# A hybrid mLSTM and latent-attention block on eight cores: two program stages joined, one weight stream, plain query panels, gate panels among the steps of the middle

**Profile.** How to read it: one execution, slowest core, us unless ns; L and a number is a source line. 1 busy time by engine, 2 the same in 40 slices (tenths; PEclk the granted TensorE clock), 3 DMA queues, 4 the chain that set the end, 5 groups by cost and what they waited for, 6 DMA issues and landing times. The chain is left out here.

```text
span 450.0 us, 5200 instructions; the slowest of 8 cores (433.8 to 450.0 us)
## 1 busy us (share of the span) xinstructions
PE 391.7 (87%) x1870; PEld 336.1 (75%) x1870; DVE 305.4 (68%) x446; ACT 250.3 (56%) x369; POOL 35.5 (8%) x46
## 2 busy tenths in 40 slices
PE   0546999999999999878688899897959999999993
PEld 0435888899999998656477798785748888888882
DVE  1497979278956888854564334367588888887874
ACT  4475544444632536667586924264548777776661
POOL 0276000000200000000002600000000000000000
PEclk9896888888888888889697999997868888888887
DMA  7979799723998896798300008389657999999801
GB/s 223 328 264 264 218 292 334 237 57 103 240 321 261 237 275 232 214 257 241 111 2 0 1 0 217 158 247 339 167 185 220 322 336 336 314 325 299 272 1 47
DMA packets 26572, 95.64 MB, mean 213 GB/s; under 512 B 2801, under 2 KB 2801, under 8 KB 26546
## 3 DMA queue, kind: packets, MB, share of 16 engines
q1 hardware_dynamic: 26546, 95.31, 68.4%
HBM read 94.77 MB, written 0.52 MB: 212 GB/s over the span
## 5 line engine op out<-in xcount | busy, mean ns | idle before, releaser
L165 ACT ACTIVATE whi<-raw 128x1024 fp32r<-128x1024 f32 (+2 forms) x65 | 67.0, 1038 | 72.8 <-PE ps L189 44.5
L172 DVE TENSOR_TENSOR wlo<-raw,whi 128x1024 fp32r<-128x1024 f32 (+2 forms) x65 | 77.3, 1200 | 35.8 <-ACT whi L165 35.4
L172 DVE TENSOR_TENSOR wlo<-xraw,whi 128x1024 fp32r<-128x1024 f32 x54 | 65.3, 1223 | 14.1 <-ACT whi L165 14.0
L187 PE MATMUL ps<-whi,uhi 128*128 128x296 f32 (+3 forms) x176 | 65.0, 369 | 4.3 <-DVE wlo L172 4.3
L165 ACT ACTIVATE whi<-xraw 128x1024 fp32r<-128x1024 f32 x54 | 56.3, 1057 | 22.3 <-PE ps L189 22.3
L189 PE MATMUL ps<-whi,ulo 128*128 128x296 f32 (+3 forms) x176 | 63.8, 362 | 0.0
L188 PE MATMUL ps<-wlo,uhi 128*128 128x296 f32 (+3 forms) x176 | 63.8, 362 | 0.0
L187 PEld LDWEIGHTS ps<-whi,uhi 128*128 128x128 f32 x176 | 38.2, 217 | 10.0 <-DVE wlo L172 6.6
L187 PE MATMUL ps<-uhi,whi 128*128 128x512 f32 (+1 forms) x96 | 37.8, 394 | 7.0 <-DVE ulo L498 7.0
L187 PE MATMUL ps<-whi,u2hi 128*128 128x512 f32 x88 | 39.8, 453 | 0.4 <-DVE u2lo L1270 0.4
L189 PEld LDWEIGHTS ps<-whi,ulo 128*128 128x128 f32 x176 | 38.3, 218 | 1.8
(11 more groups left out here) (258 smaller groups left out, 695.7 us busy)
## 6 DMA issues: line engine op xcount, KB each, us to landing
raw<-in_panels SPq DMA_DIRECT2D x58, 512.0 KB, 7.0
xraw<-in_panels SPq DMA_DIRECT2D x54, 512.0 KB, 7.8
ada_raw<-in_w_ada SPq DMA_DIRECT2D x16, 1024.0 KB, 7.9
gsig<-in_w_ada SPq DMA_DIRECT2D x8, 1024.0 KB, 8.1
arena<-in_x SPq DMA_DIRECT2D x4, 1024.0 KB, 13.3
raw<-in_panels SPq DMA_DIRECT2D x4, 384.0 KB, 8.4
raw<-in_panels SPq DMA_DIRECT2D x3, 444.0 KB, 12.9
wuq<-in_w_uq SPq DMA_DIRECT2D x1, 768.0 KB
```

What stands on the lines that cost most here:

```text
L165: act.activation(m.whi[:, n % SLOTS, 0:width(n)], raw(m, n), ACT.Copy).then_inc(m.w_hi, 1)
L172: dve.tensor_tensor(m.wlo[:, n % SLOTS, 0:width(n)], raw(m, n), m.whi[:, n % SLOTS, 0:width(n)], ALU.subtract).then_inc(m.w_lo, 1)
L187: pe.matmul(out, lhs[0], rhs[0], start=start, stop=False)
```

**Starting point.**

| what | value |
| --- | --- |
| median of the timed runs | 448.04 us (446.51 to 449.57) |
| profiled execution, its own time | 451.73 us |
| span of its slowest core (core 1) | 450.0 us |
| spans of the eight cores | 433.8 to 450.0 us |
| mean granted clock, core 1 / fastest core | 0.835 / 0.900 |
| TensorE matmul busy | 391.7 us (87%) |
| VectorE busy | 305.4 us (68%) |
| ScalarE busy | 250.3 us (56%) |
| HBM read | 94.77 MB, 212 GB/s over the span |

**Computes.**

```python
ada = jax.nn.silu(c) @ w_ada[l] + b_ada[l]
sh1, sc1, gt1, sh2, sc2, gt2 = [a[:, None, :] for a in jnp.split(ada, 6, axis=-1)]
u = rmsnorm(h, g_mix[l]) * (1.0 + sc1) + sh1
z = u @ w_in[l]
(qm, km, vm, om, ipre, fpre, q_lat, kv_lat, kr_raw, gate_m, gate_a) = split_cols(z, IN_SIZES)
qk = jax.nn.silu(causal_conv(jnp.concatenate([qm, km], axis=-1), conv_w[l], conv_b[l]))
hm = mlstm_chunkwise(qh, kh, vh, log_i, log_f)          # 4 heads of 128
hm = sigmoid(om) * rmsnorm(hm) * g_mhead;  y_m = hm @ w_branch_m[l]
cq = rmsnorm(q_lat, g_q_lat[l]);  ckv = rmsnorm(kv_lat, g_kv_lat[l])
oa = mla_attention(...)                                 # 8 heads over the latent ckv
y_a = oa @ w_branch_a[l]
y = jax.nn.sigmoid(gate_m) * y_m + jax.nn.sigmoid(gate_a) * y_a
h = h + gt1 * (y @ w_out[l])
u2 = rmsnorm(h, g_ffn[l]) * (1.0 + sc2) + sh2
gu = u2 @ w_ffn_in[l]
h = h + gt2 * ((jax.nn.silu(g_) * up) @ w_ffn_out[l])
return rmsnorm(h, g_final)
```

**Patch.**

- The blocks `project` and `mix` become one program: each engine runs the list of the first, then that of the second, and named semaphores order what the block's end ordered before.
- All weights and adaLN pieces come in one stream of loads (`LOADS`) through eight buffers (`raw` and `xp`); for the last gates four, from the branches on twelve. A piece of 128x1024 has a wait of its own.
- c is loaded as one row and spread over the partitions by matmuls; x is transposed as it lands and scaled by the spread row norms when it is copied out of PSUM (`scaled`).
- The panels of queries, query latent and output gate are no longer split: `whole_columns` and its like do one plain f32 matmul with the raw panel and `u_late`. The queries and their latent now come ahead of the values, the output gate behind them.
- The 16 gate panels move from the end of the first part to places among the steps of the second, all through one PSUM bank that is copied out; their sigmoid is taken in the tail.
- The numerators of the mLSTM move ahead of the softmax heads. adaLN dots 28 to 43 run in the middle, 44 to 47 in the tail. Gains `g_q_lat` and `g_kv_lat` are applied as per-partition scales.

```diff
-RAW, XRAW, SLOTS = 4, 8, 4
-
-
-NADA, FIRST, ADA_SLOTS = 24, KT, 3
-
-ADA_BEFORE = {P_V + 1: (11,), P_V + 3: (12,), P_QM: (13,), P_QM + 1: (14,), P_QM + 2: (15, 16), P_QM + 3: (17,),
-              P_QL: (18, 19), P_OM: (20, 21), P_OM + 1: (22, 23)}
+RAW, XP, XRAW, SLOTS = 4, 4, 8, 4
+
+
+NADA = 6 * KT
+
+
+def run(first, n):
+    return tuple(range(first, first + n))
+
+
+def ada(first, n):
+    return run(NPANEL + first, n)
+
+
+LOAD_X = ada(0, 2)
+LOAD_KEYS = (P_KM, *ada(2, 4), P_KM + 1, *ada(6, 4), P_KM + 2, *ada(10, 4), P_KM + 3, *ada(14, 2))
+LOAD_VALUES = (*run(P_LV, 3), *ada(16, 2), P_V, *run(P_QM, 4), *run(P_QL, 2), *ada(18, 4), P_V + 1, P_V + 2, *ada(22, 3), P_V + 3, *ada(25, 3),
+               *run(P_OM, 4), *run(P_G, 4))
+LOAD_GATES = (*run(P_G + 4, 4), *ada(28, 2), *run(P_G + 8, 4), *ada(30, 2))
+LOAD_LAST_GATES = (*run(P_G + 12, 4), *ada(32, 2), *run(P_BM, 2))
+LOAD_BRANCH = (*ada(34, 2), P_BM + 2, *ada(36, 2), P_BM + 3, *ada(38, 6), *run(P_BA, 4))
+LOAD_TAIL = (*ada(44, 4), *run(P_OUT, NPANEL - P_OUT))
+LOADS = ((run(0, RAW + XP), LOAD_X + LOAD_KEYS + LOAD_VALUES + LOAD_GATES), (run(0, RAW), LOAD_LAST_GATES),
+         (run(0, RAW) + run(RAW + XP, XRAW), LOAD_BRANCH + LOAD_TAIL))
...
+def load(sp, m, n):
+
+    slot, _, last = WHERE[n]
+    if last is not None:
+        if whole(last):
+            sp.wait_ge(m.raw_used, last - P_QM + 1)
+        elif last >= NPANEL:
+            sp.wait_ge(m.ada_done, last - NPANEL + 1)
+        else:
+            sp.wait_ge(m.w_lo, nth(last) + 1)
+    src = m.io.w_ada[n - NPANEL] if n >= NPANEL else m.io.panels[n, :, 0:width(n)]
+    sp.dma_start(raw(m, n), src).then_inc(m.raw_landed[slot], 16)
+
+
+def ada_dot(dve, m, i):
+
+    w = raw(m, NPANEL + i)
+    landed(dve, m, NPANEL + i)
+    dve.scalar_tensor_tensor(out=w, in0=w, scalar=1.0, in1=m.csil[:, :], op0=ALU.mult, op1=ALU.mult,
+                             accum_out=m.ada[:, i:i + 1]).then_inc(m.ada_done, 1)
...
+def whole_columns(pe, m, bank, n, k0, kn_, n0, start, stop):
+
+    landed(pe, m, n)
+    w = kn(raw(m, n), kn_)
+    for k in range(kn_):
+        mm = pe.matmul(banks(m, bank, n0), m.u_late[:, k0 + k, CONV:HALO], w[:, k, :], start=start and k == 0, stop=stop and k == kn_ - 1)
+    mm.then_inc(m.raw_used, 1)
...
+        def on_sync(sp):
+            sp.dma_start(csil[0:1, :], io.c).then_inc(c_landed, 16)
+            sp.dma_start(m.ident, io.const[:, K_ID:K_ID + P]).then_inc(const_landed, 16)
             for i in range(4):
+                if i == 3:
+                    for n in LOAD_X:
+                        load(sp, m, n)
                 sp.dma_start(xs[:, 2 * i:2 * i + 2, :], io.x[2 * i * P:(2 * i + 2) * P, :].rearrange("(t p) n -> p t n", p=P)).then_inc(x_landed[i], 16)
-                if i == 0:
-                    sp.dma_start(m.const[:, :], io.const).then_inc(const_landed, 16)
...
+            def spread(i):
+
+                act.wait_ge(rms_spread, i + 1)
+                if i >= 2:
+                    act.wait_ge(xt_scaled, 2 * i - 2)
+                act.activation(sq[:, i % 2, :], banks(m, 6, D)[:, 2 * i * P:2 * (i + 1) * P], ACT.Copy).then_inc(rms_wide, 1)
...
+            squares = (temp[:, 0, :], m.lat[:, :, :].rearrange("p t n -> p (t n)")[:, 0:D])
             for t in range(NC):
                 act.wait_ge(x_landed[t // 2], 16)
                 if t >= 2:
                     act.wait_ge(sq_done, t - 1)
-                elif t:
-                    act.wait_ge(c_sil, 1)
-                act.activation(temp[:, t % 2, :], xs[:, t, :], ACT.Square, accum_out=m.stat[:, t:t + 1]).then_inc(sq_done, 1)
+                act.activation(squares[t % 2], xs[:, t, :], ACT.Square, accum_out=m.stat[:, t:t + 1]).then_inc(sq_done, 1)
+                if t == 0:
+                    act.wait_ge(c_spread, 1)
+                    act.activation(csil[:, :], banks(m, 6, D), ACT.Copy).then_inc(c_ready, 1)
+                elif t % 2 == 0:
+                    spread(t // 2 - 1)
+            split_hi(act, m, P_KM)
+            spread(NC // 2 - 1)
...
+            act.wait_ge(m.raw_used, P_OM - P_QM)
+            act.activation(m.qlat[:, :], banks(m, 2, QR), ACT.Copy).then_inc(m.z_drained, 1)
...
+            high(P_V + 1, 1)
+            act.wait_ge(lat_rms, 1)
+            for t in range(NC):
+                act.activation(m.ckv[:, t, :], m.ckv[:, t, :], ACT.Copy, scale=m.stat[:, 3 * NC + t:3 * NC + t + 1]).then_inc(m.ckv_ready, 1)
             act.wait_ge(ang_ready, 1)
             act.activation(m.cs[:, :, :], ang[:, :, :], ACT.Sin).then_inc(sin_ready, 1)
-            high(P_QM + 2, 1)
-            for t in range(NC):
-                values(t)
-            split_hi(act, m, P_QM + 3)
-            high(P_QL, 2)
-            high(P_OM, 4)
-            high(P_G, 2)
-            act.wait_ge(m.w_used, P_QL + 2)
-            act.activation(m.qlat[:, :], banks(m, 4, QR), ACT.Copy).then_inc(z_drained, 1)
-            act.wait_ge(z_drained, 1)
-            act.wait_ge(lat_sq, NC)
-            act.activation(m.sq[:, 0, :], m.qlat[:, :], ACT.Square, accum_out=m.stat[:, 4 * NC:4 * NC + 1]).then_inc(ql_sq, 1)
-            high(P_G + 2, 2)
-            act.wait_ge(m.w_used, P_OM + 4)
-            act.activation(m.gos[:, :], banks(m, 5), ACT.Sigmoid).then_inc(z_drained, 1)
-            act.wait_ge(ada_done, NADA)
-            for i in range(4):
-                high(P_G + 4 * i + 4, 4 if i < 3 else 0)
-                if i == 2:
-                    act.wait_ge(conv_acc, 5)
-                    act.activation(m.qt[:, :, :], m.qt[:, :, :], ACT.Silu)
-                act.wait_ge(m.w_used, P_G + 4 * i + 4)
-                act.activation(m.gsig[:, i * BANK:(i + 1) * BANK], banks(m, (6 + i) % 8), ACT.Sigmoid).then_inc(z_drained, 1)
-
-        @block.vector
-        def _(dve):
+            high(P_V + 2, 1)
+            act.wait_ge(ql_rms, 1)
+            act.activation(m.qlat[:, :], m.qlat[:, :], ACT.Copy, scale=m.stat[:, 4 * NC + 1:4 * NC + 2]).then_inc(m.qlat_ready, 1)
+            high(P_V + 3, 1)
+            act.wait_ge(conv_acc, 5)
+            act.activation(m.qt[:, :, :], m.qt[:, :, :], ACT.Silu).then_inc(m.qt_ready, 1)
+            high(P_G, 3)
+            for i in range(NC):
+                values(i)
...
-            def normed(t):
-                dve.wait_ge(rms_ready, t // 2 + 1)
-                dve.tensor_scalar(xs[:, t, :], xs[:, t, :], m.stat[:, NC + t:NC + t + 1], None, ALU.mult).then_inc(x_normed, 1)
-
-            def turned(t):
+            def scaled(t):
 
                 dve.wait_ge(x_turned, t + 1)
-                dve.tensor_copy(xs[:, t, :], banks(m, 2 * (t % 3), D)).then_inc(xt_dve, 1)
-
-            for t in range(4):
-                normed(t)
-            turned(0)
-            normed(4)
-            normed(5)
-            turned(1)
-            turned(2)
-            normed(6)
-            normed(7)
-            turned(3)
-            dve.wait_ge(c_sil, 1)
-
-            dve.wait_ge(b_ready, 1)
+                dve.wait_ge(rms_wide, t // 2 + 1)
+                spread = sq[:, t // 2 % 2, t % 2 * P:(t % 2 + 1) * P].unsqueeze(1).broadcast_to([P, KT, P])
+                dve.tensor_tensor(kn(xs[:, t, :], KT), kn(banks(m, 2 * (t % 3), D), KT), spread, ALU.mult).then_inc(xt_scaled, 1)
...
+        def on_pe(pe):
+            pe.wait_ge(ready, 4)
+            pe.wait_ge(c_sil, 1)
+            for half, c in enumerate(HALVES):
+                mm = pe.matmul(banks(m, 6 + half), m.ones[0:1, :], crow[:, c], start=True, stop=True)
+            mm.then_inc(c_spread, 1)
             pe.wait_ge(const_landed, 16)
-            pe.wait_ge(ready, 4)
+
+            def spread_rms(i):
+
+                if i == 0:
+                    pe.wait_ge(c_ready, 1)
+                pe.wait_ge(rms_ready, i + 1)
+                for t in (2 * i, 2 * i + 1):
+                    mm = pe.matmul(banks(m, 6, D)[:, t * P:(t + 1) * P], m.stat[:, NC + t:NC + t + 1].broadcast_to([P, P]), m.ident, start=True, stop=True)
+                mm.then_inc(rms_spread, 1)
 
             def turn(t):
-                pe.wait_ge(x_normed, t + 1)
+                pe.wait_ge(x_landed[t // 2], 16)
                 if t >= 3:
-                    pe.wait_ge(*((xt_dve, t - 2) if t < 7 else (xt_act, 1)))
+                    pe.wait_ge(xt_scaled, t - 2)
...
+            pe.wait_ge(late_ready, 1)
+            for first in range(2):
+                for j in range(4):
+                    landed(pe, m, P_QM + j)
+                    w = kn(raw(m, P_QM + j), 2)
+                    for t in (first, first + 2):
+                        if j == 0 and first == 0:
+                            pe.wait_ge(v0_drained, t // 2 + 1)
+                        for k in range(2):
+                            mm = pe.matmul(banks(m, t // 2)[:, t % 2 * HALO:(t % 2 + 1) * HALO], w[:, k, t * P:(t + 1) * P], u_late[:, 2 * j + k, :],
+                                           start=j + k == 0, stop=j == 3 and k == 1)
+                    if first:
```

(230 more changed lines are left out.)

569 lines of the change are left out of this document (261 added, 308 removed).

**Predicted.** The prediction took TensorE to bound most of the first part and latencies the early middle. Start -9, middle -18 and +10 given back sum to -17 us, from 448 to 431 us, 80% range 417 to 446.

**Effect.** The kernel now needs 7.1% more time.

The changed kernel takes 484.98 us (median, 483.06 to 486.78) against 451.25 us before: a ratio of 1.0714, 95% interval 1.0678 to 1.0750. It is 7% slower. The profiled execution has a span of 482.9 us on its slowest core, core 7, and its eight cores lie between 479.5 and 482.9 us.

A forecast was written before the change was run, and what follows sets the result against it.

The forecast's parts named there:

- 9 us less at the start: Start: transposing x as it lands, with c as one row, removes VectorE passes before the transposes; keys 9 us earlier.
- 18 us less in the middle: First middle part and gates: gate panels moved into TensorE's gaps there take 51 us together instead of 69, 18 us less.
- 10 us given back: Middle and tail: 6 us for a lower clock, 2 us for dots and splits between heads, 2 us in the tail.
- a middle that gains nothing, 459 us: Slower case: in-order ScalarE and VectorE lists stall the chain at every head, tail loads start behind; about 459 us, slower 0.08.
- 6 us there for a clock of 0.81: Middle: kept busy, it may stay at clock 0.81 instead of 1.00, costing its 45 dense microseconds about 6 us.
- 2 us for VectorE's dots and splits: Heads: adaLN dots and splits between the heads on VectorE delay the softmax chain by about 2 us.
- The plain panels: Queries, query latent, output gate: one plain matmul makes queries 3 us faster, the other two about 3 us slower; sum zero.
- The tail: Tail: four adaLN dots and more loads there cost 2 us.

**Why the prediction was wrong.**

The prediction was 431 us in a range of 417 to 446, from 448: 9 us less at the start, 18 us less in the middle by moving the gate panels into TensorE's gaps, 10 us given back. Measured were 485 us against 451 us.

**The main cause, and the step that failed: the middle.** The prediction took 51 us for gates and steps together, for 69 us before; it assumed that a matmul put into a gap of TensorE's list fills that gap. Its 69 us run to 247 us, into the heads' own dense matmuls. Up to the first scores the stage was 59.6 us before, so that the forecast means 42 us; the changed kernel took 75.7 us, 16.1 us more instead of 18 us less. The gates' matmuls need a panel that ScalarE has rounded and VectorE has subtracted, and those two engines work their lists in order as well. There the split of a gate panel stands behind the copy of the step that TensorE does just ahead of that panel. One turn of this, in the timeline of the changed kernel (start us, duration, then the idle time and what ended it):

```profile
234.41 0.60 ACT L827 ACTIVATE xraw<-ps 128x512 f32<-128x512 f32 x1 [6.19 <-PE ps L1095]
234.91 1.26 ACT L841 ACTIVATE xraw<-xraw,a_cols 128x128 f32<-128x128 f32 x4
236.07 1.04 ACT L218 ACTIVATE whi<-raw 128x1024 fp32r<-128x1024 f32 x1
```

VectorE's next line of the same timeline is the rest of that panel:

```profile
237.15 1.51 DVE L225 TENSOR_TENSOR wlo<-raw,whi 128x1024 fp32r<-128x1024 f32 x1 [7.37 <-ACT whi L218]
```

TensorE's line behind it is the first matmul of the panel:

```profile
238.71 0.80 PE L240 MATMUL ps<-whi,uown_hi 128*128 128x512 f32 x1 [4.33 <-DVE wlo L225]
```

And later in TensorE's timeline come the next score matmuls and the first matmul of the next panel:

```profile
241.44 1.91 PE L1095 MATMUL ps<-qt,arena 128*128 128x128 f32 x8
...
247.68 0.80 PE L240 MATMUL ps<-whi,uown_hi 128*128 128x512 f32 x1 [4.34 <-DVE wlo L225]
```

ScalarE waits 6.19 us for the score matmuls, copies them, takes four exponentials and only then rounds panel 14; VectorE waits 7.37 us for that, and TensorE 4.33 us for both. Then it starts over with panel 15, 9.0 us later, where six matmuls in a row were 1.6 us at the clock of the kernel before. The waits for such a rest in this stage are 18.1 us. The Trainium skill, "Perfetto Trace Analysis", section "Tensor Engine Instruction (MATMUL, LD_WEIGHTS)", says that ScalarE and VectorE are strictly first in, first out; the timeline agrees: panel 14, whose load was issued before 207 us, was rounded at 236.07 us, right behind the copy and the exponentials ahead of it.

The clock fell with the waits: 0.64 and 0.53 in the stretches from 228 to 252 us, where TensorE waited 4.3 us at a time, and 0.87 to 1.00 in the same stage once the waits were gone. How the loss divides between the waits and the lower clock was not taken apart. The Trainium skill, "TensorE: Matmul & The Clock Gate", section "HAM oscillation — how this bites in real kernels", tells that waits between groups of matmuls throttle the array's clock; these rows agree.

The run that changed only places in ScalarE's and VectorE's lists (the splits up to four panels ahead, with four dots and two copies of gate sums) shows it: the stage took 46.0 to 47.1 us on two cores, 29 us less, and the kernel 450.45 us beside 447.51 us before. On one and the same chip the stage took 68.6 to 76.5 us over eight cores in the changed kernel and 47.8 to 48.3 us with the splits ahead (and further edits at its end and behind it). So the loads, the eight buffers and TensorE's own order are not the cause. With all gate panels in one run the stage took 60 us and the kernel 460.8 us, ratio 1.0283.

The idea behind the forecast was sound, given operands that are ready, but its 18 us were too many. The stage before, core 1, from the last matmul of the output gate at 177.7 us to the first scores (length; busy us and records of TensorE's matmuls, its weight loads, VectorE, ScalarE, GpSimd; granted clock, DMA share, GB/s):

```profile
177.70:237.60 59.90, 46.15 (x222) 34.83 (x220) 36.73 (x60) 41.94 (x57) 0.96 (x2) 0.83 0.59 168
```

TensorE was busy for 46.2 of its 59.9 us and idle for 13.8. Behind the gates, where the prediction saw hardly any work for TensorE, it was busy for 19.2 of 28.6 us (209 to 237.6 us). With the splits ahead the stage took 46 to 48 us, 11 to 14 us less than before the change. The prediction did name the in-order lists of ScalarE and VectorE as the way to a slower kernel, but with a chance of 0.08 and as a middle that gains nothing, 459 us; the middle lost 16 us. The prediction did not look for the split's place in the lists, which the diff shows without any run.

**The heads.** The prediction gave back 6 us there for a clock of 0.81 and 2 us for VectorE's dots and splits. They took 67.7 us against 53.0. The clock was little of it, as the same stage of both kernels shows (core 1 before, core 7 changed):

```profile
237.60:290.60 53.00, 50.49 (x296) 44.04 (x296) 20.04 (x39) 26.44 (x69) 11.10 (x9) 0.96 0.26 80
```

```profile
251.40:319.10 67.70, 53.04 (x280) 44.97 (x280) 37.28 (x67) 23.16 (x48) 3.50 (x3) 0.90 0.39 125
```

The granted clock was 0.96 and 0.90, and TensorE was busy only 2.6 us longer; the rest of the 14.7 us is waiting. Two waits stand out. The numerators, now ahead of the heads, wait 4.5 us for the last decays, whose exponentials ScalarE takes only behind the first head's. And two of the adaLN pieces could be loaded only after VectorE had split the first branch panels at heads 3 and 4. At the longest wait of TensorE, 5.04 us, VectorE's list had, ahead of the copy that TensorE needed, 1.81 us of waiting for the last piece, its dot, the split of a branch panel (1.22 us) and the last steps of the mLSTM's normalization (2.8 us, 1.13 of them a wait for GpSimd). First VectorE's timeline of the changed kernel, then TensorE's line that waited:

```profile
304.56 1.23 DVE L210 SCALAR_TENSOR_TENSOR raw<-raw,csil 128x1024 f32<-128x1024 f32 x1 [1.81 <-DMA raw<-in_w_ada]
...
309.60 0.68 DVE L1009 COPY arena<-ps 128x512 f32<-128x512 f32 x1
```

TensorE, the transposes of the next head:

```profile
310.33 1.11 PE L1177 MATMUL ps<-const,prob 128*128 128x128 f32 x4 [5.04 <-DVE arena L1009]
```

With the branch splits two heads earlier and the last decays ahead of the heads, besides the splits ahead, the heads took 56.3 to 60.1 us, 8 to 10 us less, and the kernel 441.01 us beside 447.51 us; the wait for the decays was gone and the waits for a copy 0.4 to 2.6 us shorter, and no run takes these two edits apart. Making the dots over 8 of their 1024 columns, the rest of the sums left out, took only 3 to 5 us off the heads of the changed kernel; in the kernel without most of those waits it brought them to 51.4 us, 5 to 9 us less. The price of the dots was hidden behind the waits: 2 us was too small a term, 6 us for the clock too large a one, and 8 to 10 us of waits were not in the sum at all.

**The start.** Expected were keys 9 us earlier, measured 1.7 (37.3 to 35.6 us on the slowest cores). Core 7 is the latest of its kernel: over eight cores the keys begin at 36.5 to 37.4 us before and at 32.6 to 35.6 us in the changed kernel, some 4 us earlier by the medians. On core 7 TensorE's wait for x shrank from 18.8 us in all to 5.3 us, but the last transposes moved only from 28.3 to 26.4 us and the wait for the first `ulo` stayed, 6.3 us for 7.0 before. VectorE still scales eight tiles, two at a time and the last two behind these transposes, now with two dots, a weight split and a wait for the spread norms in between (VectorE's timeline of the changed kernel):

```profile
27.34 1.21 DVE L225 TENSOR_TENSOR wlo<-raw,whi 128x1024 fp32r<-128x1024 f32 x1
29.75 2.36 DVE L509 TENSOR_TENSOR arena<-ps,sq 128x1024 f32<-128x1024 f32 x2 [1.20 <-ACT sq L371]
```

The step that failed is that a wait removed from TensorE's rows was taken as time removed. This is read from the trace; no run isolated it.

**The plain panels.** One plain f32 matmul in place of three fp32r ones was expected to take 3 us off the queries and to add 3 us to query latent and output gate, a sum of zero. The queries took 8.7 us against 12.7 us, the query latent 4.2 us against 3.3 us and the output gate 8.4 us against 6.3 us: 1 us less. This step was right.

**The tail.** Expected 2 us more for four dots and more loads; it took 4.2 us more. The wait ahead of the transposes of y grew from 2.1 us to 5.6 us, and ahead of the sum that it waits for VectorE now has four dots of 1.2 us each, whose pieces are loaded only from the tail's start at 320.1 us. That too is read from the traces, not tried.

**What to carry to other kernels.**

Work moved into the gaps of one engine fills them only if its operands are made ahead on the other engines. For each moved piece, follow its operand back through every in-order list: if its maker stands behind a step that waits for the work just ahead of the consumer, each piece costs a full round trip, and the splits belong some pieces ahead, as far as buffers allow (up to four here). A gap is priced by its idle time: here 13.8 us were idle in 59.9 us, 18 us were forecast, and 11 to 14 us came back once the operands were ready. A long dot or a wait for a load in such a list has the same effect, and shows only once the larger waits are gone.

**What the runs showed of the hardware.**

The granted clock of the dense first part differed by core, chip and moment for one and the same kernel. The two lines are the stretch from 38 to 144 us of the kernel before, core 1 and core 2 of one die, each from its own view of stretches (columns as in the stretches above):

```profile
38.00:144.00 106.00, 106.00 (x519) 97.00 (x518) 77.66 (x124) 51.44 (x78) 6.50 (x6) 0.82 0.76 232
```

```profile
38.00:144.00 106.00, 106.00 (x575) 96.89 (x574) 86.14 (x145) 55.80 (x86) 6.74 (x6) 0.98 0.77 247
```

A clock of 0.82 against 0.98 made the keys to the values take 118.1 us on core 1 and 106.9 us on core 2. The Trainium skill, "TensorE: Matmul & The Clock Gate", section "Seeing it yourself", tells of a limiter that holds a whole die at 13/16 of the clock under dense matmuls of several cores; the 0.82 (0.81 in most of the shorter stretches) agrees, that two cores of one die differed does not, and here the measurement decides. The changed kernel had 0.81 on all eight cores in its first profile, and in a later one 0.814 on one die and 0.872 on the other, 480.5 us against 462.4 us. Whether the kernel has a part in it stays open: on the chip of the later profile the mean clock of a core was above 0.85 in 30 of 56 records of the kernel before and in 10 of 40 of the changed one. A difference of 4% between two single profiles can be only that; stages taken apart from one another hold better.
